# A buffer for each of seven input tiles, and another order of the first transfers, in a hybrid encoder step on eight cores

**Profiler page.** How to read it: one execution, slowest core, us unless ns; L and a number is a source line. 1 busy time by engine, 2 the same in 40 slices (tenths; PEclk the granted TensorE clock), 3 DMA queues, 4 the chain that set the end, 5 groups by cost and what they waited for, 6 DMA issues and landing times.

```text
span 555.6 us, 10212 instructions; the slowest of 8 cores (547.8 to 555.6 us)
## 1 busy us (share of the span) xinstructions
PE 489.7 (88%) x3914; PEld 446.3 (80%) x3914; DVE 253.6 (46%) x596; ACT 215.8 (39%) x498; POOL 207.7 (37%) x350
## 2 busy tenths in 40 slices
PE   2644989998999699899889999999887999999994
PEld 1433876987989599699669879989777999999993
DVE  2275467999999955434434442125444201100002
ACT  2536757545442425535573573335432111100002
POOL 0363171989786074757626453233200000000000
PEclk9976999898999899999999999999996999999998
DMA  7956502210020310221240120061399999984001
GB/s 230 300 171 227 206 2 80 76 44 36 0 88 2 122 69 2 75 83 47 90 153 1 47 94 2 25 223 48 107 307 338 304 334 361 308 271 184 1 1 40
DMA packets 17391, 70.87 MB, mean 128 GB/s; under 512 B 3856, under 2 KB 6808, under 8 KB 10688
## 3 DMA queue, kind: packets, MB, share of 16 engines
q1 hardware_dynamic: 17344, 70.22, 38.1%
HBM read 68.44 MB, written 1.76 MB: 126 GB/s over the span
## 4 chain that ended last, share of the span: by engine, by line
PE 62%; DVE 21%; DMA 5%; ACT 5%; issue 5%; SPq 1%; POOL 1%; ACTq 0%; DVEq 0%
PE psum L1326 24%; PE psum L1315 21%; DVE mask_bias L1677 8%; DMA idx_score<-in_xT_other 3%; PE psum L1353 3%; DVE select_state L1717 3%; PE psum L1406 2%; PE psum L1544 2%; DVE w_split L1795 2%; PE psum L1511 2%; DVE x_split L1789 1%; PE psum L1611 1%; DMA x<-in_xT_own 1%; DMA x_in_more<-in_xT_other 1%; PE psum L1455 1%
## 5 line engine op out<-in xcount | busy, mean ns | idle before, releaser
L1326 PE MATMUL psum<-w_split,x_split 128*128 128x256 f32 x1344 | 176.2, 289 | 0.9 <-ACT att_qT L1007 0.9
L1326 PEld LDWEIGHTS psum<-w_split,x_split 128*128 128x128 f32 x1344 | 167.7, 193 | 2.7 <-ACT att_qT L1007 1.4
L1007 ACT ACTIVATE z_tiles<-psum,rms 128x256 f32<-128x256 f32 (+1 forms) x64 | 30.2, 472 | 99.7 <-PE psum L1326 92.2
L829 POOL TENSOR_TENSOR rope_tmp<-z_tiles,sin 128x128 f32<-128x128 f32 (+1 forms) x64 | 30.3, 473 | 91.5 <-ACT z_tiles L1007 90.3
L1315 PE MATMUL psum<-h,w_late 128*128 128x132 f32 x512 | 60.9, 282 | 0.0
L1315 PEld LDWEIGHTS psum<-h,w_late 128*128 128x128 f32 x512 | 60.2, 193 | 0.0
L1268 POOL TENSOR_TENSOR w_split<-w_raw,w_split 128x256 fp32r<-128x256 f32 x64 | 50.9, 827 | 24.1 <-ACT w_split L1007 23.7
L1315 PE MATMUL psum<-u,w_late 128*128 128x132 f32 x512 | 57.8, 276 | 0.0
L1315 PEld LDWEIGHTS psum<-u,w_late 128*128 128x128 f32 x512 | 57.7, 190 | 0.0
L1326 PE MATMUL psum<-w_split,own_split 128*128 128x256 f32 x336 | 46.9, 300 | 9.4 <-DVE w_split L1795 9.4
L1326 PEld LDWEIGHTS psum<-w_split,own_split 128*128 128x128 f32 x336 | 44.4, 206 | 11.1 <-issue 11.1
(11 more groups left out here) (230 smaller groups left out, 746.8 us busy)
## 6 DMA issues: line engine op xcount, KB each, us to landing
w_late<-in_w_chunks SPq DMA_DIRECT2D x36, 1024.0 KB, 9.9
w_raw<-in_w_chunks SPq DMA_DIRECT2D x15, 1024.0 KB, 5.0
x_in_more<-in_xT_other SPq DMA_DIRECT2D x5, 512.0 KB, 12.1
heads_out<-in_x_other SPq DMA_DIRECT2D x4, 512.0 KB, 6.6
x_rows<-in_x_other SPq DMA_DIRECT2D x3, 512.0 KB, 6.9
w_raw_more<-in_w_chunks SPq DMA_DIRECT2D x1, 1024.0 KB, 16.0
idx_score<-in_xT_other SPq DMA_DIRECT2D x2, 512.0 KB, 11.7
z_tiles<-in_cache_kT SPq DMA_DIRECT2D x4, 256.0 KB, 3.0
```

What stands on the lines that cost most here:

```text
L829: chain(eng.tensor_tensor(b, exchanged(v), s, ALU.mult))
L1007: return act.activation(out, in_, ACT.Copy, scale=scale)
L1326: ins = pe.matmul(ps[0:r, bank, 0:w], tile_split(t, a, k), halves[:, b, k, 0:w], start=q == 0, stop=q == len(passes) - 1)
```

**Old kernel.**

| What | Value |
|---|---|
| Time, median of 3 runs | 554.44 us (553.41 to 555.1) |
| The profiled execution: its own time, its span | 557.7 us, 555.6 us (core 4) |
| Spans of all cores | 547.8 to 555.6 us |
| Granted TensorE clock, mean by core | 0.956 to 0.962 |
| Busy share PE, PEld, DVE, ACT, POOL | 88%, 80%, 46%, 39%, 37% |
| Chain that ended last | PE 62%, DVE 21%, DMA 5%, ACT 5%, issue 5% |
| KB: tile, weight chunk, cos, sin, consts, tail weights | 512, 1024, 320, 640, 379.5, 288 |
| KB: own columns, sample columns, sample rows, own rows | 528, 128, 128, 512 |

**Task.**

```python
h = rms_norm(x, norm1)
q_r, k_r, v_r, g_r, q_a, k_a, v_a, q_i, k_i, w_i = split(h @ w_in)      # rope on q_*, k_*
o_r, s_new = retention_chunkwise(q_r, k_r, v_r, s0, 64)                 # 4 heads x 128
y_r = silu(g_r) * group_norm(o_r) * gn_gain
scores = sum_h relu(q_i . k_i * 64**-0.5) * w_i * 8**-0.5               # 8 index heads x 64, one key a frame
idx = top_k(where(admissible, scores, -1e30), 256)                      # sample: 136
y_a = softmax_attention(q_a, k_a[idx], v_a[idx])                        # 8 heads x 64
x = x + concat(y_r, y_a) @ w_out
x = x + relu(rms_norm(x, norm2) @ w_up)**2 @ w_down
y = rms_norm(x, norm_final)
# outputs: y, k_a, v_a, k_i and s_new, for the prompt and for the sample
```

**Change tried.** Tile 0 stays in the room of the scores and tiles 1 to 3 in `x_in_more`; tiles 4, 5 and 6 go to room that is used later (`zs`, `gate`, `qs`), so that none of the seven transfers waits for a buffer. `qs` is first written by the rotation of query chunk 0, which gets a wait for all rests. The transfers go out in another order: tile 0 ahead of the second weight chunk, tile 1 and the constants ahead of the third, then tiles 2 to 6, and only then the tail weights, cos, sin, the gains of the group norm and the rows. In the list, tiles 0 to 3 are prepared one place or more earlier, between the first products.

```diff
-COL_SLOTS = 4
+COL_SLOTS = OTHERS
...
     product(("sm", "Q", 0))
+    tl += [("prep", 0)]
     product(("Q", 1, T_OWN))
-    tl += [("prep", 0)]
+    tl += [("prep", 1)]
     split_now(CHUNK_NO[("R", 0)])
     product(("sm", "Q", 1))
+    tl += [("prep", 2)]
     product(("Q", 0, T_MINE))
-    tl += [("prep", 1), ("rows", T_SMP), ("rstd", 1), ("prep", 2), ("prep", 3)]
+    tl += [("prep", 3), ("rows", T_SMP), ("rstd", 1)]
     tl += [("prep", 4), ("prep", 5), ("prep", 6), ("rw",)]
...
-                    xst2 = sb("x_in_more", [P, COL_SLOTS - 1, KT * P])
+                    xst2 = sb("x_in_more", [P, 3, KT * P])
...
-            return xst2[:, t % COL_SLOTS - 1, 0:KT * n] if t % COL_SLOTS else score[:, 0:KT * n]
+            if t == 0:
+                return score[:, 0:KT * n]
+            if t < 4:
+                return xst2[:, t - 1, :]
+            return (zs[:, :, :].rearrange("p a c -> p (a c)"), gate[:, :, :].rearrange("p a c -> p (a c)"),
+                    qs[:, :, :, :, :].rearrange("p k h a d -> p (k h a d)"))[t - 4]
...
-        def cols_free(eng, t):
-
-            if t != "q" and t != T_SMP and t >= COL_SLOTS:
-                eng.wait_ge(x_lo, PREP.index(t - COL_SLOTS) + 1)
...
             for i in range(2):
                 load_rows(i)
+            load_cols(0)
             load_w(1)
-            load_w(2)
-            load_cols(0)
-            load_rows(2)
             load_cols(1)
             sp.dma_start(cst[:, :], io["consts"]).then_inc(const_in, 16)
-            sp.dma_start(gcol[:, :], io["gain_cols"]).then_inc(gain_in, 16)
-            load_cols(2)
+            load_w(2)
+            load_rows(2)
+            for t in range(2, OTHERS):
+                load_cols(t)
             load_w(3)
-            load_cols(3)
+            loaded = 4
             sp.dma_start(cos[:, :, :], io["cos"]).then_inc(table_in, 16)
             sp.dma_start(sin[:, :, :], io["sin"]).then_inc(table_in, 16)
-            for t in range(4, OTHERS):
-                load_cols(t)
-            loaded = 4
+            sp.dma_start(gcol[:, :], io["gain_cols"]).then_inc(gain_in, 16)
             for i in range(3, len(ROWS)):
                 load_rows(i)
...
                         dve.wait_ge(table_in, 32)
+                        dve.wait_ge(x_lo, len(PREP))
```

More of the change, by code:

```diff
@@ L911, in load_cols @@
             def load_cols(t):
-                cols_free(sp, t)
                 src = {"q": "xT_own", T_SMP: "xT_sample"}.get(t)
```

**After the run.** Change in run time: -0.37%.

| | Before | After |
|---|---|---|
| Median, 6 runs each | 554.78 us (553.41 to 555.1) | 552.18 us (551.5 to 555.48) |
| Ratio | | 0.9963, 95% interval 0.9947 to 0.998 |
| Profiled execution, slowest core's span | 557.7, 555.6 us | 551.5, 549.4 us |
| Mean span of its eight cores | 550.85 us | 548.16 us |

The kernel became 0.37% faster, 2.6 us between the medians. The forecast was 546.7 us (543.5 to 550.5), 7.7 us and 1.4% faster: the right direction, three times too much.

A forecast was written before the change was run, and what follows sets the result against it. The last input tile was taken to hold TensorE at the start. Product 7.5 to 9 us earlier, up to 1.6 from the clock, less 1 to 2 for late rows: about 7.7 us, giving 546.7 us (543.5 to 550.5).

The forecast's parts named there:

- TensorE waits at the start for the last tile: Ahead of the index-key product, TensorE was said to be held by the last input tile, running dry 11.40 us before it.
- 13 us of waits for buffers: At the start, three transfers waited 13.0 us in all for buffers, making the last tile late; the change removes these waits.
- The start of the product before the change: Baseline for the index-key product: start at 49.30 us, forecast to move to 40 to 42, a gain of 7.5 to 9.
- The landing of the tiles: Input transfers up to tile 6, about 8.5 MB, were to be in at about 32 us, or 34 with latency, not 43.9.
- The term for GpSimd: Tiles come faster than GpSimd takes them (2.09 us each alone), and it shares time with VectorE: 2 to 3 us added.
- The clock: In the first half of the index-key product, a shorter gap may return part of the clock: up to 1.6 us gained.
- The 1 to 2 us charged for the late rows: Tile rows land behind everything and ScalarE squares four of them before going on with the queries: 1 to 2 us lost.
- an early shift reaches the end: After the product, a chain of TensorE and VectorE keeps its order, so the shift of about 7.7 us should reach the end.

**Why the direction was right and the size wrong.**

The main cause: the last of the seven tiles no longer waited for a transfer, but GpSimd, which multiplies the tiles by their gains, could not take them faster. It began tile 2 at 25.8 us, after 4.1 us of idle time for that tile's transfer, and needed 14.3 us for tiles 2 to 6, 2.9 us each. The first index-key product, which needs all tiles, therefore started at 43.28 us (mean of the cores) instead of 46.39, and the kernel was 0.37% faster. With the gains all but left out it started at 37.57, and the kernel was 1.0% faster than before; with VectorE's rests of the tiles all but left out the last three gains took 1.9 us each and the product started at 40.24. Whether tile 2 ahead of the third weight chunk would start this work earlier was not tested.

Step by step:

- That TensorE waits at the start for the last tile was right: the idle time ahead of the product was 9.0 to 11.4 us before and 6.4 to 9.5 after.
- The forecast put the late tile down to 13 us of waits for buffers, and counted the new order as help. The waits alone were not what counted. With the seven buffers and everything else as before, the ratio was 0.999 (0.9977 to 1.0003). GpSimd waited for tile 4, whose transfer stood behind cos and sin; with just these two moved behind the tiles the product came 1.8 us earlier. Yet the new order with the four buffers gained nothing either (1.0029, 0.9997 to 1.0062), because SyncE's waits then held up the rows: TensorE waited up to 2.1 us for the queries behind them.
- The start of the product before the change, taken as 49.30 us, failed as a baseline. It was read from the slowest core, the only one that the page shows. The eight cores started the product at 45.11 to 49.30, mean 46.39: 2.9 us of the forecast gain of 7.5 to 9 were never there. The profiled execution itself took 557.7 us, 2.9 above the median, and in 28 other executions of the kernel before, this core was never the slowest.
- The landing of the tiles, forecast for 32 to 34 us, was not the error: tile 5 was in at 30.1, and with the gains left out GpSimd could take tile 6 at 31.2 to 32.9. The term for GpSimd was mis-sized. The forecast added 2 to 3 us for it and came to 40 to 42 for the product; the trace of the changed kernel (core 0) gives 25.8 + 14.3 = 40.1 for the gains, and then 3.3 for rounding, rest and the tail weights' split: 43.4. A gain was taken as 2.09 us. Alone it took 1.90, but where VectorE worked beside it one tile took GpSimd 2.84 us from start to start, not far below gain and rest alone together (1.90 + 1.23). The Trainium skill (SBUF — State Buffer, "Who interferes with whom") states that a VectorE instruction with two inputs in SBUF contends with a GpSimd instruction that reads SBUF, and calls the ports that the two share an exclusive lock. By that rule a small rest has to wait for the whole gain, and the trace of the kernel with the rests left out agrees: 16 columns took 1.72 us during a gain and 0.16 after it.
- The clock gave nothing back, where up to 1.6 us had been forecast. The first half of the product took 7.28 us (mean of the cores) after the shorter gap and 6.88 before. On core 0 TensorE had done nothing since 36.65 us; the granted clock was 0.50, the lower of its two levels (1.2 GHz), from 42 us on and came back only within the product. The window rows of core 0 around the start of the product show it (the clock is the third number from the end):

```profile
40.00:42.00 2.00, 0.00 (x0) 0.00 (x0) 1.96 (x2) 1.85 (x4) 0.12 (x1) 0.93 0.28 115
42.00:44.00 2.00, 0.56 (x2) 0.42 (x3) 1.97 (x6) 2.00 (x5) 1.32 (x1) 0.50 0.02 6
44.00:46.00 2.00, 2.00 (x7) 1.31 (x6) 1.90 (x4) 2.00 (x5) 1.09 (x3) 0.50 0.38 115
46.00:48.00 2.00, 2.00 (x7) 1.19 (x6) 0.77 (x3) 1.92 (x6) 0.00 (x0) 0.50 0.57 180
48.00:50.00 2.00, 2.00 (x10) 1.42 (x9) 0.40 (x2) 0.00 (x0) 0.00 (x0) 0.87 0.84 205
50.00:52.00 2.00, 2.00 (x12) 0.93 (x11) 0.00 (x0) 1.01 (x2) 0.00 (x0) 1.00 0.87 285
```

- The 1 to 2 us charged for the late rows of the seven tiles did not come due in the changed kernel: ScalarE squared them from 43.06 us on (core 0) without a wait, and TensorE waited for the queries on no core. They came due in the kernel without gains, whose product was earlier: there ScalarE waited for the rows' transfer, and TensorE 1.9 to 3.4 us for the queries on six cores. In the forecast's sum this term and the clock's nearly cancelled, so missing both cost it little; that was luck.
- That an early shift reaches the end was right. From the first product of a weight chunk with tile 0, which follows the index-key product, every kernel took 486.7 to 487.2 us to the end (means of the cores of one execution each).

In sum: 46.39 - 43.28 = 3.1 us at the product, 0.4 lost to the slower clock in it, 2.7 us (63.65 - 60.94) at the products of tile 0, and 2.6 us between the medians. Of the 7.5 to 9 us forecast at the product, 2.9 went with the baseline and another 1.3 to 3.3 with GpSimd's term (43.28 instead of 40 to 42).

**What to carry to other kernels.**

When a wait for data is removed, add up what the next engine in the chain needs for all pieces, at the duration that its rows show while its neighbours are busy, not its shortest one. Read a start milestone on every core before it goes into a sum: the page shows the slowest core, and its lateness can be that of one execution. More buffers and a better order can be worth nothing alone and something together, when an issuing queue has one line and a wait in it holds up all that stands behind.

**What the runs showed of the hardware that had not been expected.**

- GpSimd and VectorE took turns by whole instructions: a gain of 128x1024 took 1.9 us alone and 2.88 with a two-input rest between, and a rest of 1.23 us alone took up to 2.8.
- With the gains left out, TensorE stood idle for 1.2 to 3.1 us ahead of the product on six cores, and its first half took 5.03 us at a granted clock of 1.00 in its first 4 us; on the other two it stood idle for 3.9 and 4.1 us, and the half took 6.7 and 6.6 us. In the changed kernel, after 6.4 to 9.5 us, it took 6.6 to 7.8, its first 2 us at 0.50.
- The cores of one execution differed by 4.2 us in the product's start before the change and by 1.3 after it. The waits for buffers do not explain it: with the new order and four buffers SyncE waited longer (23 us) and the cores differed by 1.6.
